# The first two weight products of a two-block transformer fed with tokens that are not yet normed

**Profiler page.** The page is one execution under the profiler, slowest core; times in us unless marked ns, Lnnn a source line. Parts: engine busy times, 40 slices in busy tenths (PEclk is TensorE's granted clock), DMA queues, the critical chain, the costliest instruction groups (busy, mean ns, idle before and its releaser), DMA issues.

```text
span 1089.9 us, 16602 instructions
## 1 busy us (share of the span) xinstructions
PE 996.9 (91%) x6894; PEld 736.4 (68%) x6894; DVE 528.6 (48%) x980; ACT 391.9 (36%) x559; POOL 498.4 (46%) x210
## 2 busy tenths in 40 slices
PE   7999999999999999999899999999959687859777
PEld 6989988788788888888798895544425243424333
DVE  1998896655367776214358554333213122212114
ACT  7345455554474544446597441000000000000003
POOL 5987699879498887888666510000000000000000
PEclk9999999999999999999999999999989898989889
DMA  9745455546469999638443889999999999999996
GB/s 380 281 166 185 148 201 192 173 190 267 173 232 396 362 362 373 263 116 325 144 155 116 351 347 416 429 425 428 425 429 425 434 427 424 431 426 426 431 422 255
DMA packets 36655, 341.96 MB, mean 314 GB/s; under 512 B 4065, under 2 KB 4449, under 8 KB 6114
## 3 DMA queue, kind: packets, MB, share of 16 engines
q1 hardware_dynamic: 35280, 337.82, 77.6%
q10 hardware_dynamic: 1298, 3.05, 0.7%
HBM read 339.81 MB, written 1.05 MB: 313 GB/s over the span
## 4 chain that ended last, share of the span: by engine, by line
PE 65%; DMA 25%; DVE 6%; ACT 3%; issue 1%; POOL 0%; DVEq 0%; SPq 0%; ACTq 0%
DMA body<-in_gu 21%; PE ps L552 15%; PE ps L554 15%; PE ps L553 15%; PE ps L1201 6%; PE ps L1243 4%; DMA body<-in_dn 4%; PE ps L1232 2%; PE ps L1182 1%; PE ps L734 1%; ACT sph L1334 1%; DVE ar L2314 1%; DVE ar L2308 1%; PE ps L1220 1%; PE ps L787 0%
## 5 line engine op out<-in xcount | busy, mean ns | idle before, releaser
L2607 POOL TENSOR_TENSOR spl<-raw,sph 128x1024 fp32r<-128x1024 f32 x204 | 496.4, 2466 | 139.5 <-ACT sph L1334 139.3
L1334 ACT ACTIVATE sph<-raw 128x1024 fp32r<-128x1024 f32 x204 | 208.3, 1055 | 109.1 <-PE ps L554 91.1
L2615 POOL TENSOR_SCALAR body<-body,SM 128x512 f32<-128x512 f32 x1 | 1.6, 1567 | 447.9 <-DVE SM L1874 447.9
L1826 ACT ACTIVATE ar<-ps 64x256 f32<-64x256 f32 x32 | 12.1, 377 | 332.9 <-PE ps L1201 332.9
L552 PE MATMUL ps<-sph,xbh 128*128 128x512 f32 x304 | 119.6, 394 | 0.4 <-DVE ar L2281 0.4
L554 PE MATMUL ps<-sph,xbl 128*128 128x512 f32 x304 | 118.5, 390 | 0.0
L553 PE MATMUL ps<-spl,xbh 128*128 128x512 f32 x304 | 118.4, 389 | 0.0
L1243 PE MATMUL ps<-ar,ar 128*128 128x512 f32 x240 | 111.6, 608 | 0.0
L552 PE MATMUL ps<-xah,sph 128*128 128x256 f32 x320 | 92.1, 288 | 0.4
L1919 DVE SCALAR_TENSOR_TENSOR ps<-ar,COL,ps 128x256 f32<-128x256 f32 x232 | 92.1, 482 | 0.0
L553 PE MATMUL ps<-xal,sph 128*128 128x256 f32 x320 | 90.5, 283 | 0.0
(11 more groups left out here) (343 smaller groups left out, 1753.6 us busy)
## 6 DMA issues: line engine op xcount, KB each, us to landing
raw<-in_stream SPq DMA_DIRECT2D x127, 1024.0 KB, 5.7
body<-in_gu SPq DMA_DIRECT2D x11, 4096.0 KB, 47.3
body<-in_dn SPq DMA_DIRECT2D x15, 2048.0 KB, 45.7
body<-in_gu SPq DMA_DIRECT2D x10, 2048.0 KB, 25.5
body<-in_gu SPq DMA_DIRECT2D x14, 1024.0 KB, 10.6
body<-in_dn SPq DMA_DIRECT2D x12, 1024.0 KB, 11.9
tops<-in_gu SPq DMA_DIRECT2D x6, 2048.0 KB, 39.9
tops<-in_dn SPq DMA_DIRECT2D x4, 2048.0 KB, 47.8
```

Of the source, the lines that this page charges most:

```text
L1334: e.activation(u.half(SPH[u.n % NSP], h), u.half(RAW[u.slot], h), ACTF.Copy).then_inc(w.up(hi_ok), 1)
L1826: e.activation(HS[x % 2][0:64, :], ps[bank_of["gu", x]][0:64, 0:256], ACTF.Silu).then_inc(w.up(hsa_ok), 1)
L2607: e.tensor_tensor(u.half(SPLO[u.n % NSP], h), u.half(RAW[u.slot], h), u.half(SPH[u.n % NSP], h), ALU.subtract).then_inc(w.up(lo_ok), 1)
```

**Timings so far.**

| | before |
|---|---|
| time, median of 3 runs (lowest to highest) | 1091.93 us (1091.67 to 1092.04) |
| span of the profiled execution (its own time is not given apart) | 1089.9 us |
| PE busy | 996.9 us, 91% of the span |
| PE busy in 0 to 5, 5 to 10, 10 to 15, 15 to 20 us | 0.00, 2.81, 4.86, 4.73 us |
| PE busy in 20 to 150 us | without a gap |
| first transpose, first product with a weight unit | 7.20 us, 13.95 us |
| second token tile lands, column constants (with `g_mix_pre`) land | 6.6 us, 7.3 us after the span's start |
| first weight unit lands | 9.15 us |

**Task.**

```python
hn = rms_norm(h, g_mix_pre[i])
proj = hn @ w_in[i]
z_sgu, z_conv, z_pool, z_gate = jnp.split(proj, SPLITS, axis=-1)
...
br_b = conformer_conv(z_conv, w_dw[i], b_dw[i],
                      g_conv_ln[i], b_conv_ln[i]) @ w_conv_out[i]
```

**Patch.** The tokens are transposed as they land, against the plain identity. Their split (`plain_high`, `low("plain", ...)`, with the gain `g_mix_pre`) goes to the tiles `XB`, and the first two units, `sig 0` and `glu 0`, are multiplied with `XB`. The norm's root is still computed; TensorE spreads its two diagonals over all partitions (`spread_root`, a product with ones), VectorE copies the result to `RSB`, and the evictions of `sig 0` and `glu 0` are multiplied with it (the second by way of the sigmoid's tile). The transposed tokens stay in their PSUM banks; VectorE multiplies them there with gain and `RSB` (`scale_plain`), and they are split to `XA` for all units from the third on. The first unit is loaded as two transfers of half a unit, its values re-ordered on the host so that each half is a whole by itself; the low part of its first half is made by VectorE and GpSimd, 512 values each. Some semaphores were merged, which moves no work.

```diff
+    units[0].half = by_rows
...
+            def norm_tile(bb, tt, ready):
+
+                w.wait_ge(*ready)
                 for k in range(8):
                     o = (k % 2) * 256 + tt * 128
                     claim(bb[k // 2])
-                    x = X[:, tt, k * 128:k * 128 + 128]
-                    if dg is None:
-                        mm = e.transpose(ps[bb[k // 2]][:, o:o + 128], x, ident)
-                    else:
-                        mm = e.matmul(ps[bb[k // 2]][:, o:o + 128], x, dg[:, 128 * tt:128 * tt + 128], start=True, stop=True)
+                    mm = e.transpose(ps[bb[k // 2]][:, o:o + 128], X[:, tt, k * 128:k * 128 + 128], ident)
...
-                H, L = k8(SPH[u.n % NSP]), k8(SPLO[u.n % NSP])
                 b = bank(name)
                 claim(b)
                 for h in range(2):
-                    c = slice(h * 128, h * 128 + 128)
+                    H, L = (k8(u.half(t[u.n % NSP], h)) if v == 0 else u.half(t[u.n % NSP], h) for t in (SPH, SPLO))
                     w.wait_ge(lo_ok, 2 * u.n + h + 1)
+                    if v == 0 and h == 0:
+                        w.wait_ge(first_ok, 1)
                     for k in range(8):
                         if ready:
                             w.wait_ge(*ready(k))
-                        mm = product(ps[b][:, h * 256:h * 256 + 256], H[:, k, c], L[:, k, c], xT[0][:, k, :],
+                        mm = product(ps[b][:, h * 256:h * 256 + 256], H[:, k, :], L[:, k, :], xT[0][:, k, :],
...
-            for tt in range(2):
-                norm_tile(bb, 0, tt, V[:, 0, :])
+            w.wait_ge(d_idn, 16)
+            for tt, d_x in enumerate((d_x0, d_x1)):
+                norm_tile(bb, tt, (d_x, 16))
             for n in range(4):
-                free[bb[n]] = [(act_lo, part_at["norm1"] + 2 * n + 2)]
-            x_in = landed("norm1", 2)
+                free[bb[n]] = [(act_lo, part_at["norm1"] + n + 1)]
+
+            def spread_root():
+
+                b = bank("rsb")
+                claim(b)
+                w.wait_ge(zero_ok, 1)
+                w.wait_ge(dg_ok, 2)
+                for tt in range(2):
+                    c = slice(128 * tt, 128 * tt + 128)
+                    mm = e.matmul(ps[b][:, c], ONES, DG[:, c], start=True, stop=True)
+                mm.then_inc(w.up(rsb_mm), 1)
+                free[b] = [(scaled_ok, 1)]
+
             for n in range(4):
-                b = fm_unit(first["glu"] + 2 * n, ("sig", n), XA, x_in)
+                x_in = XA if n else XB
+                ready = landed("norm1", 1) if n else landed("plain", 2)
+                b = fm_unit(first["glu"] + 2 * n, ("sig", n), x_in, ready)
                 free[b] = [(sig_ok, n + 1)]
-                b = fm_unit(first["glu"] + 2 * n + 1, ("glu", n), XA, None)
+                if n == 0:
+                    spread_root()
+                b = fm_unit(first["glu"] + 2 * n + 1, ("glu", n), x_in, None)
...
-                w.wait_ge(raw_sem[u.slot], u.landed)
+                if u.n == 0:
+                    w.wait_ge(d_half, 16)
+                else:
+                    w.wait_ge(raw_sem[u.slot], u.landed)
                 for h in range(2):
                     if h and between:
                         between()
+                    if h and u.n == 0:
+                        w.wait_ge(raw_sem[u.slot], u.landed)
...
-            for tt, d_x in enumerate((d_x0, d_x1)):
-                w.wait_ge(d_x, 16)
-                if tt:
-                    own()
+            def first_square(tt):
+
+                w.wait_ge((d_x0, d_x1)[tt], 16)
                 e.activation(TMP[:, 0:1024], X[:, tt, :], ACTF.Square, accum_out=ss1[:, tt:tt + 1])\
                     .then_inc(w.up(nsq_ok), 1)
-                w.wait_ge(d_idn, 16)
+
+            def plain_high(n):
+
+                w.wait_ge(n_mm, n + 2)
+                high(("norm1", n), XB, 2 * n, lambda k: col("g_mix_pre", k))
+
+            def norm1_high(n):
+
+                w.wait_ge(scaled_ok, (3, 5, 8, 10)[n])
+                e.activation(XA[0][:, 2 * n:2 * n + 2, :], k2(ps[bank_of["norm1", n]]), ACTF.Copy).then_inc(w.up(act_hi), 1)
+
+            first_square(0)
+            w.wait_ge(d_idn, 16)
+            w.wait_ge(d_col, 16)
+            plain_high(0)
+            plain_high(1)
+            split_one()
+            plain_high(2)
+            plain_high(3)
+            own()
+            first_square(1)
+            for tt in range(2):
                 root(ss1[:, tt:tt + 1], 1.0 / D).then_inc(w.up(nsq_ok), 1)
-                diagonal(tt, ss1, V[:, 0, :])
+            for tt in range(2):
+                diagonal(tt)
             split_one()
-            w.wait_ge(d_col, 16)
-            for n in range(4):
-                w.wait_ge(n_mm, n + 2)
-                high(("norm1", n), XA, 2 * n, lambda k: col("g_mix_pre", k))
+            norm1_high(0)
+            norm1_high(1)
+            w.wait_ge(scaled_ok, 6)
+            e.activation(TMP[:, 0:512], ps[bank_of["sig", 0]][:, :], ACTF.Sigmoid).then_inc(w.up(sig_ok), 1)
+            split_one()
+            norm1_high(2)
+            norm1_high(3)
             e.dma_start(WS, I["ws"]).then_inc(d_ws, 16)
             e.dma_start(BSR, I["b_sgu_s"].rearrange("a h i -> a (h i)")[0].partition_broadcast(128)).then_inc(d_ws, 16)
-            for n in range(4):
+            take(first["glu"] + 1)
+            for n in range(1, 4):
...
-            w.wait_ge(d_idn, 16)
+            w.wait_ge(d_col, 16)
+            low("plain", ("norm1", 0), XB, 0, lambda k: col("g_mix_pre", k))
+            w.wait_ge(hi_ok, 1)
+            own()
+            e.tensor_tensor(SPLO[0][:, 0:512], RAW[units[0].slot][:, 0:512], SPH[0][:, 0:512], ALU.subtract).then_inc(w.up(first_ok), 1)
+            for n in range(1, 4):
+                low("plain", ("norm1", n), XB, 2 * n, lambda k: col("g_mix_pre", k))
             for tt in range(2):
-                inverse(0, tt, ss1)
-            for n in range(4):
-                low("norm1", ("norm1", n), XA, 2 * n, lambda k: col("g_mix_pre", k))
+                inverse(tt, ss1, 3 + tt)
+            w.wait_ge(rsb_mm, 1)
+            own()
+            e.tensor_copy(RSB, ps[bank_of["rsb"]][:, 0:256]).then_inc(w.up(scaled_ok), 1)
+
+            def scale_plain(n):
+
+                for i in range(2):
+                    v = ps[bank_of["norm1", n]][:, 256 * i:256 * i + 256]
+                    own()
+                    e.scalar_tensor_tensor(out=v, in0=v, scalar=col("g_mix_pre", 2 * n + i), in1=RSB, op0=ALU.mult, op1=ALU.mult)\
+                        .then_inc(w.up(scaled_ok), 1)
+
+            rsb2 = RSB.unsqueeze(1).broadcast_to((128, 2, 256))
+            scale_plain(0)
+            scale_plain(1)
+            v = k2(ps[bank_of["sig", 0]])
+            w.wait_ge(half_used, 2)
+            own()
+            e.tensor_tensor(v, v, rsb2, ALU.mult).then_inc(w.up(scaled_ok), 1)
+            low_bank("norm1", 0, bank_of["norm1", 0], XA)
+            low_bank("norm1", 1, bank_of["norm1", 1], XA)
+            scale_plain(2)
+            low_bank("norm1", 2, bank_of["norm1", 2], XA)
+            scale_plain(3)
+            low_bank("norm1", 3, bank_of["norm1", 3], XA)
+            w.wait_ge(sig_ok, 1)
+            own()
+            e.tensor_tensor(k2(TMP[:, 0:512]), k2(TMP[:, 0:512]), rsb2, ALU.mult).then_inc(w.up(scaled_ok), 1)
...
-            split_one()
+            e.memset(ONES, 1.0).then_inc(w.up(zero_ok), 1)
+            w.wait_ge(hi_ok, 1)
+            e.tensor_tensor(SPLO[0][:, 512:1024], RAW[units[0].slot][:, 512:1024], SPH[0][:, 512:1024], ALU.subtract)\
+                .then_inc(w.up(lo_ok), 1)
+            w.wait_ge(hi_ok, 2)
+            e.tensor_tensor(SPLO[0][:, 1024:2048], RAW[units[0].slot][:, 1024:2048], SPH[0][:, 1024:2048], ALU.subtract)\
+                .then_inc(w.up(lo_ok), 1)
+            begun[0] = 1
...
+                    if v == 0:
+                        e.dma_start(RAW[u.slot][:, 0:1024], I["stream"][0, :, 0:1024]).then_inc(d_half, 16)
+                        e.dma_start(RAW[u.slot][:, 1024:2048], I["stream"][0, :, 1024:2048]).then_inc(raw_sem[u.slot], 16)
+                        continue
...
+    stream[0] = stream[0].reshape(128, 8, 2, 128).transpose(0, 2, 1, 3).reshape(128, -1)
```

More of the change, by code:

```diff
@@ L284, in program @@
         SQ = ar(10480, 2048, 8)
+        DG, RSB, ONES = V[:, 0, 0:256], V[:, 1, 0:256], V[:, 1, 256:384]
         ADA = ar(0, 6144)
@@ L425, in program @@
         raw_sem += slot_sem[0:2]
-        d_x0, d_x1, d_idn, d_cst, d_col = (sem(n) for n in ("d_x0", "d_x1", "d_idn", "d_cst", "d_col"))
+        d_x0, d_x1, d_idn, d_cst, d_col, d_half = (sem(n) for n in ("d_x0", "d_x1", "d_idn", "d_cst", "d_col", "d_half"))
         d_ws, d_gmp, d_ada, d_gfp, d_p, d_wr, d_gfi, d_out = (sem(n) for n in (
@@ L431, in program @@
         hi_ok, lo_ok, half_used = sem("hi_ok"), sem("lo_ok"), sem("half_used")
```

(89 more changed lines are left out.)

**Effect.** About level: a run takes 0.39% more time than it did.

The changed kernel takes 1096.28 us (median of 6 runs, 1095.69 to 1096.53) against 1091.99 us (6 runs, 1090.93 to 1093.53): a ratio of 1.0039, with a 95% interval of 1.0028 to 1.0049. It is 4.3 us slower. The profiled execution spans 1094.8 us.

The account below looks back on a forecast made before the run. TensorE was taken to bound the stretch from 20 to 150 us. Unit one's 3.2 us gain would be given back by late second and third units, a sum near zero: 1091.6 us, range 1089.3 to 1093.3.

Parts of the forecast that it names:

- first product: Start of unit one on TensorE: put at 11.4 us, after the first half unit's rounding and a halved low part of some 1.2 us.
- 5.8 us a unit: TensorE's time per unit before the change, read from unit ends just ahead of 21.08 us and at 26.9 us.
- give-back through late weights: Third unit on TensorE: ScalarE rounds its weights only behind the sigmoid, at 23.6 us; start about 26.8, against 26.7 before.
- way to a faster kernel: Third unit's weights split without waiting so long: faster by 2.4 us, 1089.5 us; chance of faster by over 0.2% 0.21.
- feared way to slower: VectorE's taps, some 3 us later, are not absorbed and delay TensorE at a later unit: 1095 us; chance of slower 0.08.

**Why the prediction was wrong.**

The prediction was 1091.6 us, no change, in a range from 1089.3 to 1093.3; the kernel took 1096.28, 4.3 us more than before.

**The main cause is TensorE's clock.** In every kernel profiled here TensorE begins at the lower of its two levels. Before the change that fell on its long transposes: they ran 0.213 us apart from 7.20 us, 0.111 us apart from 13.27, and ended at 13.88, so that the clock was up when the first product came at 13.95, and all of the first three units ran at full pace. The change makes the transposes of the un-normed tokens early and half as long (3.55 us for 6.68): they end at 8.55 us, and the first product comes at 11.94. Now there is a gap of 3.39 us, and a second of 2.88 us ahead of the third unit, and behind each the granted clock was 0.50 for about 3 us. The cost is 1.41 us in the first unit and 1.47 in the third. With both gaps filled by transposes that feed nothing, and no other edit, the clock came up at 10.2 us and stayed up through the three units, the third unit was evicted at 33.36 us instead of 35.95, and the kernel took 1092.92 us against 1092.36 for the one before (1.0005, interval 0.9996 to 1.0014): what is left, 0.56 us, is not clear of the noise. The Trainium skill, "TensorE: Matmul & The Clock Gate" (What's actually happening), says that the slow state is the default and that activity releases the engine from it; the trace agrees, with transposes 0.213 us apart at the start of each kernel and a granted clock of 0.50 behind both gaps.

**The step that failed** is "5.8 us a unit", taken from a stretch in which TensorE never idled and carried over to units behind gaps. From 11.94 the first unit took 7.25 us, not the 6.3 that the prediction gave it (5.84 with the gap filled); the third took 7.52 to its eviction, against 6.05 with the gaps filled. The prediction counted a gap as its own length and nothing behind it, and did not see that the work it removed from the front, the long transposes, was what had kept TensorE busy, and brought its clock up, while it waited.

**The give-back through late weights was right.** The prediction had the third unit begin at 26.8 us, because ScalarE rounds its weights only behind the sigmoid, which waits for the spread root, the scalings and a table load. (From 21.8 us, where it has the bank scaled, its own terms add up to 27.0.) With both gaps filled it began at 27.31. In the changed kernel it was 28.43, and the copy of the spread root on VectorE, which begins there at 19.84 and with the gaps filled at 18.79, shows where the rest comes from: the slow first unit delays all of that chain by 1.05 us. So even without the clock nothing is gained: the first unit ends sooner, and the third waits. The prediction's way to a faster kernel, 2.4 us for weights of the third unit that are split sooner, was not there either. With those weights rounded early and the first gap filled, TensorE waited 1.43 us for the low parts of the normed tokens instead, the third unit was evicted only 0.37 us sooner than before the change, and the kernel took 1092.33 us against 1092.36.

**The first product came 0.5 us later than predicted** (11.94 for 11.4). The low part of the first half unit was shared, 512 values each, and priced as half of GpSimd's 2.34 us. GpSimd took 1.77 us for its 512, with VectorE's subtraction of 0.69 us under way at the same time; then it took 2.38 for 1,024. The Trainium skill, "GPSIMD Engine Reference" (1. Specifications), has GpSimd share its SBUF interfaces with VectorE, with contention when a VectorE instruction reads two operands from SBUF, as this one does. The trace fits that: 1.77 is 0.60 over the half of 2.34, and the two subtractions overlapped for 0.64 us. It does not show it, since a part of each GpSimd instruction's time that does not shrink with its length would look the same; no run took the sharing out by itself.

**The feared way to slower did not come.** The prediction's path to a slower kernel was the taps, some 3 us late on VectorE. They were 4.5 us late (33.12 for 28.66), and VectorE still had its 10.5 us of idle time ahead of the pooling work. The delay that TensorE has at the third unit, 3.35 us, is what it has at 172 us (3.36) and at 520 us (3.35).

**What stays open** is the last microsecond, from 3.35 us at the opening to 4.3 in the medians (4.9 between the two profiled executions). In the execution after, a later spell at half clock fell on other instructions than before: the turn of the normed tokens at 523 us had products of 421 ns instead of 273, and the delay was 4.0 us behind it. It was 3.6 us at 760 us and 4.9 at the end. With both gaps filled, 1.0 us was lost behind 760 us against the same execution of the kernel before, so single executions do not tell whether that part is the change's; no run isolated it.

**What to carry to other kernels.**

Price a gap on TensorE as its length and the products behind it at half clock, which cost 1.4 to 1.5 us behind each of the two gaps of some 3 us here; then look at what the engine did in that gap before the change, since work that seems wasteful may be what brings the clock up and keeps it there. An earlier first product is worth only what the next unit's inputs allow: here the third unit's weights stood behind a chain on two other engines, and 2 us at the front came to nothing. Filling a known gap with products that feed nothing is a cheap test of whether the clock is the cause.

**What the runs showed of the hardware.**

TensorE began each of these executions at the lower level, and when the clock first rose differed. In the kernel before it was at 13.2 us, after 6.0 us of transposes. The changed kernel and the one that rounds the third unit's weights early have the same 16 transposes, from about 5 to 8.5 us: in the one the clock rose at 8.3 us, with the last of them, in the other not until 17.7 us, when the first unit had been under way for 5.9 us.

The clock need not fall within the gap. Behind the gap of 2.88 us the first products, from 28.43 to 28.8 us, still went at full pace, and then the clock fell to 0.50 until 32.1 with TensorE at work all the while.

The length of the gap did not settle it. A last wait of 1.44 us in the middle of the third unit, with 0.24 us shortly before it, was followed by half clock from 31.4 to 34.7 us in the kernel that rounds the third unit's weights early; in the kernel that also fills the first gap, a wait of 1.43 us at the same place was not.

In one run the granted clock of the profile read 1.00 from 11.8 to 17.6 us while 27 products took 5.8 us, the pace of the lower level; its first clock record is at 17.7 us, and the profile reads 1.00 where there is no record yet. The products' own spacing (0.21 or 0.12 us) is the safer reading. The Trainium skill, "TensorE: Matmul & The Clock Gate" (Seeing it yourself), warns that the clock's trace events have been seen to be unreliable; no run here shows that, since from the first record on the spacing agreed with the records in the openings read here.

Two engines that share one subtraction did not halve it: the two parts took 0.69 and 1.77 us, and they ended 1.8 us after the first began, against 2.38 us for 1,024 values on GpSimd alone.
